# Expert gate, up and down products with the tokens stationary, in alternating column halves

## The edit

All three products now hold the sample's tokens stationary (high or low part, 128 tokens) and stream 512 weight columns, and all 12 chunks are 256 full rows. Within a 128-row block each of the three products (high x high, high x low, low x high) is done for column half 0 and then for half 1, which lie in different PSUM banks. The prompt's tokens go through the plain fp32 form of the old down product in all three phases, right after the phase's sample products. The results of gate and up now have tokens on partitions, so the hidden rows are turned by TensorE transposes and split into high and low parts before the down product. A raw chunk is freed by the prompt product that reads it.

```diff
-    EC = 256
-    NRG, NER, NES = 4, 8, 6
-
-    SLOT = 4 * KD * EC
+    NER, NES = 8, 6
+    DR = 2
+
+    SLOT = 4 * DR * D
...
+    def load_expert(sp, e, i, j):
+        rows = slice(DR * P * (j % NPH), DR * P * (j % NPH + 1))
+        w = (w_eg, w_eu, w_ed)[j // NPH]
+        sp.dma_start(eraw[raw_slot(i, j)][:], w[bass.ds(e, 1), rows, :].rearrange("a (k p) n -> p (a k) n", p=P)).then_inc(
+            er_loaded[raw_slot(i, j)], 16)
...
+    def sums_s(i, phase):
+
+        return pairs[(i + phase) % 2]
+
+    def sums_p(i, phase):
+
+        return bank[4 + (i + phase) % 2][:, 0:PC]
...
-            def body(e, _i, _g, _before, after):
-                for j in range(NRG):
-                    wait_lo(sp, e, j)
-                    sp.sem_inc(sp_passed, 1)
-                    load_expert(sp, e, j + NRG)
-                wait(sp, down_p, e)
-                sp.sem_inc(sp_passed, 1)
-                for j in range(NGU, NCH):
-                    load_expert(sp, e, j)
-                if after:
-                    for j in range(NRG, NGU):
-                        wait_lo(sp, e, j)
+            def body(e, i, _g, _before, after):
+                for j in range(NCH):
+                    jn = j + NER
+                    if after or jn < NCH:
+                        sp.wait_ge(mm5_p, NCH * e + j + 1)
                         sp.sem_inc(sp_passed, 1)
-                        load_expert(sp, e + 1, j - NRG)
-
+                        load_expert(sp, e + jn // NCH, (i + jn // NCH) % PACK, jn % NCH)
+
+            wait_lo(sp, 0, 3)
+            for j in (6, 7):
+                load_expert(sp, 0, 0, j)
             run_experts(sp, body)
...
+            def hidden_hi(e, b):
+                act.wait_ge(h_tr, 3 * e + b + 1)
+                nc.scalar.activation(hid[:, KH * b:KH * (b + 1), 0:CAP_S],
+                                     pair_bank[:, b, :].rearrange("p (k t) -> p k t", t=CAP_S),
+                                     ACT.Copy).then_inc(h_hi, 1)
+
+            def silu(e, i, s):
+
+                if s == 0:
+                    act.wait_ge(mm5, NCH * e + NPH)
+                    nc.scalar.activation(rows_s[:], sums_s(i, GATE)[:].rearrange("p a n -> p (a n)"),
+                                         ACT.Silu).then_inc(silu_ready, 1)
                 else:
-                    act.wait_ge(xp_cp, group + 1)
-                    nc.scalar.activation(xp[:, :, CAP_S:CAP], xpT[:, :, CAP_P * i:CAP_P * (i + 1)],
-                                         ACT.Copy).then_inc(x_hi, 1)
-
-            def hidden_hi(e, q):
-                act.wait_ge(h_ready, 4 * e + q + 1)
-                nc.scalar.activation(hid[:, 2 * q:2 * q + 2, 0:CAP_S], hidf[:], ACT.Copy).then_inc(h_hi, 1)
-
-            def y_out(e, s):
+                    act.wait_ge(mm5_p, NCH * e + NPH)
+                    nc.scalar.activation(rows_p[:], sums_p(i, GATE), ACT.Silu).then_inc(silu_ready, 1)
...
+                    if j == 7:
+                        for b in range(2):
+                            hidden_hi(e, b)
+                        if after:
+                            for b in range(2):
+                                x_split(e + 1, b, sums_s(nxt, GATE))
...
+            def hidden_rows(e, i):
+
+                dve.wait_ge(silu_ready, 2 * e + 1)
+                dve.wait_ge(mm5, NCH * e + 2 * NPH)
+                for a in range(2):
+                    cols = slice(512 * a, 512 * a + 512)
+                    nc.vector.tensor_tensor(rows_s[:, cols], sums_s(i, UP)[:, a, :], rows_s[:, cols],
+                                            ALU.mult).then_inc(h_ready, 1)
+                dve.wait_ge(silu_ready, 2 * e + 2)
+                dve.wait_ge(mm5_p, NCH * e + 2 * NPH)
+                nc.vector.tensor_tensor(rows_p[:], sums_p(i, UP), rows_p[:], ALU.mult).then_inc(h_ready, 1)
+
+            def hidden_lo(e, b):
+                dve.wait_ge(h_hi, 2 * e + b + 1)
+                k = slice(KH * b, KH * (b + 1))
+                nc.vector.tensor_tensor(hid[:, k, CAP_S:], pair_bank[:, b, :].rearrange("p (k t) -> p k t", t=CAP_S),
+                                        hid[:, k, 0:CAP_S].bitcast(F32), ALU.subtract).then_inc(h_lo, 1)
+
+            def hidden_prompt(e, i):
+                dve.wait_ge(h_tr, 3 * e + 3)
+                nc.vector.tensor_copy(hid_p[:].rearrange("p (c b) t -> p b c t", b=2),
+                                      sums_p(i, UP).rearrange("p (b c t) -> p b c t", b=2, t=CAP_P)).then_inc(h_lo, 1)
...
+            def hidden_turned(e, b):
+
+                pe.wait_ge(h_ready, 3 * e + b + 1)
+                for k in range(KH):
+                    ins = nc.tensor.transpose(pair_bank[:, b, k * CAP_S:(k + 1) * CAP_S],
+                                              rows_s[:, (KH * b + k) * P:(KH * b + k + 1) * P], ident[:])
+                ins.then_inc(h_tr, 1)
+
+            def hidden_prompt_turned(e, i):
+
+                pe.wait_ge(h_ready, 3 * e + 3)
+                for b in range(2):
+                    ins = nc.tensor.transpose(sums_p(i, UP)[:, b * P:(b + 1) * P], rows_p[:, b * P:(b + 1) * P],
+                                              ident[:])
+                ins.then_inc(h_tr, 1)
+
+            def sample(i, j, tokens):
+                wh, wl = ehi[j % NES], elo[j % NES]
+                sums = sums_s(i, j // NPH)
                 for kk in range(DR):
-                    k = DR * (j - NGU) + kk
-                    th, tl = hid[:, k, 0:CAP_S], hid[:, k, CAP_S:]
-                    for a in range(2):
-                        cols = slice(512 * a, 512 * a + 512)
-                        out = pair_bank[:, a, :]
-                        nc.tensor.matmul(out, th, wh[:, kk, cols], start=(k == 0), stop=False)
-                        nc.tensor.matmul(out, th, wl[:, kk, cols], start=False, stop=False)
-                        ins = nc.tensor.matmul(out, tl, wh[:, kk, cols], start=False, stop=(k == KD - 1))
-                return ins
-
-            def down_prompt():
+                    k = DR * (j % NPH) + kk
+                    th, tl = tokens[:, k, 0:CAP_S], tokens[:, k, CAP_S:]
+                    for n, (t, w) in enumerate(((th, wh), (th, wl), (tl, wh))):
+                        for a in range(2):
+                            ins = nc.tensor.matmul(sums[:, a, :], t, w[:, kk, 512 * a:512 * a + 512],
+                                                   start=(k == 0 and n == 0), stop=(k == KD - 1 and n == 2))
+                ins.then_inc(mm5, 1)
+
+            def prompt(i, phase):
+                sums = sums_p(i, phase)
                 for k in range(KD):
-                    rows = down_rows(eraw[raw_slot(NGU + k // DR)])
+                    rows = eraw[raw_slot(i, NPH * phase + k // DR)]
+                    t = hid_p[:, k, :] if phase == DOWN else xpT[k // KH][:, k % KH, CAP_P * i:CAP_P * (i + 1)]
                     for c in range(PACK):
-                        ins = nc.tensor.matmul(y_prompt[CAP_P * c:CAP_P * (c + 1), :], hid_p[:, k, :],
+                        ins = nc.tensor.matmul(sums[CAP_P * c:CAP_P * (c + 1), :], t,
                                                rows[:, k % DR, PC * c:PC * (c + 1)], start=(k == 0),
                                                stop=(k == KD - 1))
-                return ins
+                    if k % DR == DR - 1:
+                        ins.then_inc(mm5_p, 1)
 
             def body(e, i, g, before, after):
-                for j in range(NGU):
+                nxt = (i + 1) % PACK
+                pe.wait_ge(x_lo, 2 * e + 2)
+                for j in range(0, NPH):
                     wait_lo(pe, e, j)
-                    wait(pe, summed, NGU * e + j - 1)
-                    if j == 0:
-                        pe.wait_ge(x_lo, 3 * e + 3)
-                    if j == 1:
-                        wait(pe, y_rdy, 2 * e)
-                    product(e, j).then_inc(mm5, 1)
-                    if after and i == PACK - 1 and j == 5:
+                    sample(i, j, xs)
+                if not before:
+                    prompt_rows(0)
+                if i == 0:
+                    pe.wait_ge(xp_cp, g + 1)
+                prompt(i, GATE)
+
+                wait(pe, y_rdy, 2 * e)
+                for j in range(NPH, 2 * NPH):
+                    wait_lo(pe, e, j)
+                    sample(i, j, xs)
+                prompt(i, UP)
+
+                for b in range(2):
+                    hidden_turned(e, b)
+                if after:
+                    x_rows(e + 1, sums_s(nxt, GATE))
+                hidden_prompt_turned(e, i)
+
+                for j in range(2 * NPH, NCH):
+                    wait_lo(pe, e, j)
+                    if j == 2 * NPH:
+                        pe.wait_ge(h_lo, 3 * e + 1)
+                    if j == 2 * NPH + 2:
+                        pe.wait_ge(h_lo, 3 * e + 2)
+                    sample(i, j, hid)
+                    if j == 2 * NPH + 2 and after and nxt == 0:
```

(228 more changed lines are left out.)

36 lines of the change are left out of this document (1 added, 35 removed).

## What the kernel has to compute

```python
def expert_choice_ffn(h, w_router, w_gate, w_up, w_down):
    ...
    aff = jax.nn.softmax((t @ w_router).astype(jnp.float32), axis=-1)
    cap = max(1, EC_CAPACITY * n_tok // N_EXPERTS)
    gate, idx = lax.top_k(aff.T, cap)
    xe = jnp.take(t, idx, axis=0)
    hid = jax.nn.silu(jnp.einsum("ecd,edf->ecf", xe, w_gate)) * jnp.einsum("ecd,edf->ecf", xe, w_up)
    ye = jnp.einsum("ecf,efd->ecd", hid, w_down) * gate[..., None].astype(h.dtype)
    out = jnp.zeros_like(t).at[idx.reshape(-1)].add(ye.reshape(-1, D))
```

## Where the time went without the edit

| | before |
|---|---|
| time, median of 3 runs | 2374.38 us (2373.83 to 2375.22) |
| profiled execution, time / span | 2373.27 us / 2371.6 us |
| busy: TensorE / weight loads | 2273.3 us (96%) / 1934.4 us (82%) |
| busy: VectorE / ScalarE / GpSimd | 1176.7 / 917.6 / 445.5 us |
| mean granted TensorE clock | 0.982 |
| expert weight loads | 3 x 64 of 1024.0 KB, median 7.5 (gate), 7.8 (up), 12.8 us (down) to landing |

### Its profile

One profiled execution on the slowest core, in us unless ns is written; L12 is line 12 of the kernel. 1 busy time (PEld: TensorE's weight loads), 2 busy tenths in 40 slices (PEclk: granted clock), 3 DMA queues, 4 the chain that ended last, 5 costly groups with the idle time before them and its releaser, 6 DMA issues. The chain is left out here.

```text
span 2371.6 us, 35716 instructions
## 1 busy us (share of the span) xinstructions
PE 2273.3 (96%) x13985; PEld 1934.4 (82%) x13985; DVE 1176.7 (50%) x1734; ACT 917.6 (39%) x1492; POOL 445.5 (19%) x296
## 2 busy tenths in 40 slices
PE   7999999999999999999999999969999998999998
PEld 5877765666788888888878878869899998899987
DVE  6444445444523331010035543877767765776774
ACT  6433333444600001211131133345655564555563
POOL 0011111110300000000000002523344443344332
PEclk9999998999999999999999999979999999999999
DMA  6300000001011112232236564577888977888874
GB/s 195 107 27 28 19 27 19 19 28 45 13 43 36 35 35 69 80 95 85 80 128 184 191 205 165 174 266 242 273 301 295 299 251 236 290 302 301 277 261 136
DMA packets 291215, 347.48 MB, mean 147 GB/s; under 512 B 12928, under 2 KB 255360, under 8 KB 290560
## 3 DMA queue, kind: packets, MB, share of 16 engines
q1 hardware_dynamic: 280096, 314.02, 40.3%
q0 software_dynamic: 10368, 31.46, 4.6%
q10 hardware_dynamic: 608, 0.00, 0.0%
HBM read 302.46 MB, written 42.99 MB: 146 GB/s over the span
## 5 line engine op out<-in xcount | busy, mean ns | idle before, releaser
L2570 PE MATMUL bank_pair<-tokens_hi_lo,ehi 128*128 128x320 f32 x2048 | 533.9, 348 | 8.8 <-issue 6.7
L2571 PE MATMUL bank_pair<-tokens_hi_lo,elo 128*128 128x160 f32 x2048 | 484.9, 237 | 0.0
L2570 PEld LDWEIGHTS bank_pair<-tokens_hi_lo,ehi 128*128 128x128 f32 x2048 | 387.2, 189 | 14.2 <-issue 14.2
L2571 PEld LDWEIGHTS bank_pair<-tokens_hi_lo,elo 128*128 128x128 f32 x2048 | 393.9, 192 | 1.2 <-issue 1.2
L2416 DVE TENSOR_TENSOR elo<-eraw,ehi 128x2048 fp32r<-128x2048 f32 x142 | 356.0, 2508 | 43.6 <-ACT ehi L2340 43.6
L2340 ACT ACTIVATE ehi<-eraw 128x2048 fp32r<-128x2048 f32 x189 | 358.5, 1905 | 2.8 <-PEq L1786 2.0
L2312 POOL TENSOR_TENSOR elo<-eraw,ehi 128x2048 fp32r<-128x2048 f32 x47 | 223.1, 4747 | 409.9 <-ACT ehi L2340 409.9
L1400 PE MATMUL bank_pair<-hT_hi,whi 128*128 128x512 f32 (+1 forms) x576 | 204.0, 354 | 1.2 <-PEq L1190 1.2
L1401 PE MATMUL bank_pair<-hT_lo,whi 128*128 128x512 f32 (+1 forms) x576 | 204.0, 354 | 0.0
L1402 PE MATMUL bank_pair<-hT_hi,wlo 128*128 128x512 f32 (+1 forms) x576 | 203.7, 354 | 0.0
L981 PE MATMUL bank_pair<-hT_hi,whi 128*128 128x512 f32 (+1 forms) x528 | 201.9, 382 | 0.0
(11 more groups left out here) (300 smaller groups left out, 4173.6 us busy)
## 6 DMA issues: line engine op xcount, KB each, us to landing
eraw<-in_w_eg SPq DMA_DIRECT2D x64, 1024.0 KB, 7.5
eraw<-in_w_eu SPq DMA_DIRECT2D x64, 1024.0 KB, 7.8
eraw<-in_w_ed SPq DMA_DIRECT2D x64, 1024.0 KB, 12.8
raw<-in_w_in SPq DMA_DIRECT2D x64, 512.0 KB, 4.1
scratch_g<-sig SPq DMA_DIRECT2D x24, 640.0 KB, 3.5
sig<-scratch_g SPq DMA_DIRECT2D x24, 512.0 KB, 3.5
wbr<-in_w_bc SPq DMA_DIRECT2D x16, 384.0 KB, 4.5
xt<-in_x SPq DMA_DIRECT2D x10, 512.0 KB, 4.5
```

Source lines behind the costliest of these rows:

```text
L2570: nc.tensor.matmul(out, wh, xp[:, k, :], start=(k == 0), stop=False)
L2571: ins = nc.tensor.matmul(out[:, HI], wl, xp[:, k, HI], start=False, stop=(k == KD - 1))
```

## Forecast, written ahead of the run

The prediction took TensorE's matmul stream to bound the expert stage: 2.5 us less per expert, 40 us over 16, minus 3 us for the up-to-down turn, about 37 us gained. It predicted 2337 us, range 2308 to 2354 us.

## Measured

Faster: a run takes 0.97% less time than it did.

The changed kernel takes 2352.47 us, median of 4 runs (2350.19 to 2352.94), against 2374.8 us for the kernel before on the same chip: a ratio of 0.9903, 95% interval 0.9886 to 0.9921. That is 22.3 us less; 37 were forecast.

A forecast was written before the change was run, and what follows sets the result against it.

The forecast's parts named there:

- TensorE bounds the experts: Expert stage: TensorE, busy 199.51 of 200 us before the change, sets the time, which follows the matmul stream.
- The old expert, 48.7 us: One expert before: gate and up 32.9 us, token transposes 0.79, down 11.10, prompt 3.60, shared prompt transposes about 0.3.
- The new expert, 46.2 us: One expert after: three down-form phases 44.1 us, plus token, hidden, prompt and shared transposes; 2.5 us less than before.
- The term for the turn's transposes: Between up and down: eight hidden transposes cost as much as the old token transposes, 0.79 us.
- Nothing for alternating banks: Sample matmuls: alternating PSUM banks priced at zero, as 0.231 us per down matmul is already near the stream itself.
- The turn from up to down, 0.2 us an expert, 3 us in all: Hidden rows, transposes, high copy, low subtraction: mostly covered by the prompt's up product and other transposes, 0.2 us left.
- Weight supply as the way to a slower time, 2400 us: Weight loads: bursts at 250 instead of 284 GB/s make 50.3 us per expert, about 2400 us; slower given 0.07.

## Afterwards

### Why the prediction was right in direction and too large

The main cause of the measured gain is TensorE's shorter stream for an expert: 46.19 us instead of 48.43 from one expert's last prompt product to the next one's where nothing is waited for, 36 us over 16 experts. The measured 22.3 us are less mainly because TensorE waited 12.4 us, in 13 of 16 experts, at the turn from up to down, for the hidden rows that VectorE multiplies. With VectorE's work on the hidden rows moved ahead of one subtraction the kernel took 2336.1 us.

- **TensorE bounds the experts.** This held: busy 196.24 of 200 us after the change, and 200.00 with the wait taken away.
- **The old expert, 48.7 us.** It is 48.43 us, plus a share of the prompt transposes that four experts have in common. The 128 pairs of gate and up matmuls at 0.257 us were the part to be replaced, 32.9 us.
- **The new expert, 46.2 us.** Two phases of 11.11 us (sample) and 3.59 us (prompt), 29.4 us, take the place of those 32.9. The term for the turn's transposes was a little small: the eight of the hidden rows cost 0.93 us without a wait and 1.09 after one, and the eight of the tokens 0.87, not 0.79. So the stream gained 2.24 us, against 2.5 in the forecast.
- **Nothing for alternating banks.** Right: with the loops exchanged, so that three products in turn use one bank, the kernel took 2351.43 us, and a phase 14.69 us either way.
- **The turn from up to down, 0.2 us an expert, 3 us in all.** This is the step that failed, in size. VectorE's multiplication does fit under the prompt's up product (1.29 us of 3.59), as it was argued, and the split into high and low parts after the transposes is nearly covered. But the forecast took VectorE to be free when the up sums are ready. In its program order the subtraction for the third down chunk came first, and that chunk came late. The term measured 12.4 us by the waits; moving the hidden rows' work ahead of that subtraction brought 16.4 us, 14.5 of them inside the experts (the rest lies ahead of the first expert product, where nothing was changed).
- **Weight supply as the way to a slower time, 2400 us.** The forecast said that the loads, held back until the prompt product at a phase's end, would come in bursts, and that these might bring only 250 GB/s. The burst was real, but the rate was not the trouble: DMA moved 295 GB/s, and with the hidden rows' work moved ahead no new stop of the products appeared. Its harm came by a detour, a load that is late for an engine which has something more urgent behind it. Spreading the loads, by doing the gate phase's prompt product in pieces, took the wait from 12.4 to 1.2 us without touching VectorE's order. Either remedy is enough for the wait; the one on TensorE costs 1.21 us an expert in switches and gained nothing (2354.78 us).

The time came out 1.5 us under the upper end of the forecast's range (2354 us). That is luck: no term of the sum held a wait of this size, and in another run, with the loops exchanged, the same wait was 15.6 us and that execution took 2355.64 us.

GpSimd has a part in that wait that was not tested by itself. VectorE's subtraction takes 2.29 us as a rule (the median of 143). The one that stands ahead of the hidden rows took 2.87 to 4.25 us in 14 of 16 experts, and in each of these a subtraction on GpSimd was under way when it started; in the other two GpSimd had just ended, and it took 2.29 us. In the last expert it took 4.25 us, started 2.11 us before the end of GpSimd's; 2.11 + 2.29 = 4.40. The Trainium skill, page "SBUF — State Buffer", section "Who interferes with whom", says that a VectorE instruction with two SBUF inputs contends with a GpSimd instruction that reads SBUF, that the ports they share are an exclusive lock, and that issue order decides who blocks. This trace agrees: the GpSimd subtraction that came first kept its 4.6 us, and VectorE's grew by nearly the overlap (timelines of GpSimd and of VectorE in the changed kernel):

```profile
2315.91 4.62 POOL L2302 TENSOR_TENSOR elo<-eraw,ehi 128x2048 fp32r<-128x2048 f32 x1 [9.31 <-ACT ehi L2327]
```

```profile
2313.30 2.29 DVE L2404 TENSOR_TENSOR elo<-eraw,ehi 128x2048 fp32r<-128x2048 f32 x1 [0.87 <-ACT ehi L2327]
2318.42 4.25 DVE L2404 TENSOR_TENSOR elo<-eraw,ehi 128x2048 fp32r<-128x2048 f32 x1 [2.83 <-ACT ehi L2327]
```

An estimate from this trace: had the subtraction taken 2.29 us in all 16 experts, some 9 of the 12.4 us would have gone (in each expert the smaller of its excess and TensorE's wait, added up). No run shows it.

### What to carry to other kernels

A new step that waits for several engines is priced by what stands ahead of it in each engine's program, not by its own duration: here a subtraction whose result was needed only about 5.5 us into the next phase held up the engine that fed TensorE, and moving one block ahead of it shortened the experts by 14.5 us with no other change. When a buffer's release moves from after the split to after the last product, its loads move too; ask which engine will then stand in order behind a late load. Where the matmul stream sets the time, count it by distances between starts, form by form; that part of the sum came within 0.3 us an expert.

### What was not expected of the hardware

Going from the 512-column fp32r form of the sample matmuls to the fp32 form of the prompt's (256 columns on 32-wide groups) and back cost about 0.4 us (1.21 us for three more such pairs in a gate phase), although the first two matmuls after the prompt show only 0.12 us (0.58 us between starts, where 0.46 is usual). With the prompt in pieces, a block of 12 sample matmuls between two pieces took 2.98 us and a piece 1.00 us; in the changed kernel 12 cost 2.78 us (a quarter of 11.11) and a quarter of the prompt 0.90. So about a third of it lies in the piece itself. And the order of PSUM banks among neighbouring matmuls made no difference that the trace can show (14.69 us a phase in both orders).
